# Layer 2's modulation products: from layer 1's MLP into the RWKV steps

**Profiler page.** One profiled execution on the slowest core, in us unless ns is written; L12 is line 12 of the kernel. 1 busy time (PEld: TensorE's weight loads), 2 busy tenths in 40 slices (PEclk: granted clock), 3 DMA queues, 4 the chain that ended last, 5 costly groups with the idle time before them and its releaser, 6 DMA issues. The chain is left out here.

```text
span 2652.4 us, 51702 instructions
## 1 busy us (share of the span) xinstructions
PE 2457.7 (93%) x21864; PEld 1973.0 (74%) x21864; DVE 1105.3 (42%) x2031; ACT 906.0 (34%) x1683; POOL 281.2 (11%) x275
## 2 busy tenths in 40 slices
PE   4999899998998888888999999989999999989999
PEld 2566579997576777776799985459999765559998
DVE  2243243333414567652433334534333334434444
ACT  1344243323213344441432323534333244433332
POOL 0000011100013334330110000001111000001111
PEclk7999999999999999999999999999999999999999
DMA  8533266664121000001666641126666212134331
GB/s 271 183 112 127 80 207 190 193 201 140 64 95 38 9 13 9 8 10 35 191 196 199 193 145 48 52 64 209 213 194 193 96 64 80 56 99 132 127 127 56
DMA packets 310245, 312.74 MB, mean 118 GB/s; under 512 B 14306, under 2 KB 308012, under 8 KB 309932
## 3 DMA queue, kind: packets, MB, share of 16 engines
q1 hardware_dynamic: 302784, 304.09, 35.9%
q10 hardware_dynamic: 7276, 5.95, 0.7%
HBM read 305.55 MB, written 4.46 MB: 117 GB/s over the span
## 5 line engine op out<-in xcount | busy, mean ns | idle before, releaser
L633 PE MATMUL psum<-parts 128*128 128x384 f32 x5376 | 958.4, 336 | 0.0
L633 PEld LDWEIGHTS psum<-parts 128*128 128x128 f32 x5376 | 929.2, 188 | 32.0 <-DVE xT L438 11.1
L700 ACT ACTIVATE parts<-slab 128x2048 fp32r<-128x2048 f32 x128 | 244.7, 1911 | 368.5 <-PE psum L633 368.5
L760 DVE TENSOR_TENSOR parts<-slab,parts 128x2048 fp32r<-128x2048 f32 x128 | 293.4, 2292 | 179.9 <-ACT parts L700 179.7
L752 POOL TENSOR_TENSOR parts<-room_mlp,parts 128x384 fp32r<-128x384 f32 x128 | 129.7, 1014 | 1895.2 <-DVE room_mlp L770 1895.2
L438 DVE SCALAR_TENSOR_TENSOR xT<-psum,mod,xT 128x128 f32<-128x128 f32 x320 | 118.0, 412 | 407.7 <-PE psum L633 280.8
L972 PE MATMUL psum<-hT,slab 128*128 128x384 f32 x512 | 184.9, 505 | 10.3 <-DVE hT L420 8.8
L770 DVE TENSOR_TENSOR room_mlp<-hT 128x384 f32<-128x384 f32 x128 | 74.4, 581 | 243.8 <-ACT hT L705 243.8
L705 ACT ACTIVATE hT<-psum 128x384 f32<-128x384 f32 x128 | 62.9, 491 | 325.4 <-PE psum L633 240.6
L972 PEld LDWEIGHTS psum<-hT,slab 128*128 128x128 f32 x512 | 94.1, 193 | 81.4 <-issue 23.4
L638 PE MATMUL psum<-parts 128*128 128x384 f32 x512 | 107.5, 368 | 25.8 <-DVE parts L760 23.5
(11 more groups left out here) (278 smaller groups left out, 3233.1 us busy)
## 6 DMA issues: line engine op xcount, KB each, us to landing
slab<-in_mlp_w SPq DMA_DIRECT2D x128, 1024.0 KB, 5.3
ada_slab<-in_ada_w SPq DMA_DIRECT2D x96, 1024.0 KB, 7.6
slab<-in_da_wqkv SPq DMA_DIRECT2D x24, 1024.0 KB, 5.5
slab<-in_rwkv_wrkv SPq DMA_DIRECT2D x12, 1024.0 KB, 5.3
slab<-in_da_wo SPq DMA_DIRECT2D x8, 1024.0 KB, 5.2
slab<-in_swa_wqkv SPq DMA_DIRECT2D x6, 1024.0 KB, 5.1
slab<-in_rwkv_wo SPq DMA_DIRECT2D x4, 1024.0 KB, 5.8
slab<-in_swa_wo SPq DMA_DIRECT2D x4, 1024.0 KB, 5.4
```

What stands on the lines that cost most here:

```text
L633: mm = nc.tensor.matmul(out, x(a), y(b), start=first and n == 0, stop=last and n == 2)
L700: nc.scalar.activation(w[:, r % 2, 0], slab[:, g % SLOTS], ACT.Copy).then_inc(sem("hi_ready"), 1)
L760: nc.vector.tensor_tensor(w[:, r % 2, 1], slab[:, (start + r) % SLOTS], w[:, r % 2, 0].bitcast(F32), ALU.subtract).then_inc(split_ready, 1)
```

**Old kernel.**

- Median of 3 executions: 2657.51 us (2656.6 to 2657.99)
- Span of the profiled execution: 2652.4 us
- PE busy: 2457.7 us (93%)
- DVE busy: 1105.3 us (42%)
- ACT busy: 906.0 us (34%)
- POOL busy: 281.2 us (11%)
- DMA, mean: 118 GB/s

**Task.**

```python
for i in range(DEPTH):
    kind = i % N_MIXERS
    sh_m_c, sc_m_c, g_m_c, sh_f_c, sc_f_c, g_f_c = modulation(c_ctx[None, :], ada_w[i], ada_b[i])
    sh_m_l, sc_m_l, g_m_l, sh_f_l, sc_f_l, g_f_l = modulation(c, ada_w[i], ada_b[i])
    h_ctx = adaln(x_ctx, sh_m_c, sc_m_c)
    h_lat = adaln(x_lat, sh_m_l, sc_m_l)
    ...
    x_ctx = x_ctx + g_m_c * o_ctx
    x_lat = x_lat + g_m_l * o_lat
    x_ctx = x_ctx + g_f_c * squared_relu_mlp(adaln(x_ctx, sh_f_c, sc_f_c), mlp_w1[i], mlp_w2[i])
    x_lat = x_lat + g_f_l * squared_relu_mlp(adaln(x_lat, sh_f_l, sc_f_l), mlp_w1[i], mlp_w2[i])
```

**Modification.** Layer 2's 24 modulation slabs become a phase of the slab ring between the RWKV projections and wo. Three slabs a step are multiplied (pe_ada) in bank G+3 ahead of the next step's first products, copied by ScalarE into a part of rstd (act_ada_rows), turned a step later into columns 448 and up of bank G+1 (pe_ada_turn) and taken by VectorE (dve_ada_take); the last group is made within the last step and turned behind it. wo's slabs are loaded once the modulation slabs leave the ring. Layer 1's MLP has no modulation work left; layers 0's and 2's keep it.

```diff
--- before.py
+++ after.py
@@ -251,6 +251,7 @@
 
 
 
+        ADA_TURN = {1: 1, 3: 2}
         ADA_GROUP = 6
         ADA_GROUPS = ADA_UNITS // ADA_GROUP
         FIRST_GROUP = 8
@@ -272,17 +273,17 @@
             mm.then_inc(sem("ada_free"), 1)
 
         def ada_load(sp, layer, it, s):
-            start_at(sp, "ada_free", layer * ADA_UNITS + s + 1 - ADA_SLOTS + it * ADA_GROUP)
+            start_at(sp, "ada_free", ADA_TURN[layer] * ADA_UNITS + s + 1 - ADA_SLOTS + it * ADA_GROUP)
             sp.dma_start(ada_slab[:, s % ADA_SLOTS], cols(I["ada_w"][layer], (it * ADA_GROUP + s) * SLAB))\
                 .then_inc(sem(f"ada_ready{s % ADA_SLOTS}"), 16)
 
         def ada_ready(eng, layer, it, s):
-            loads = (layer * ADA_UNITS + s) // ADA_SLOTS + 1
+            loads = (ADA_TURN[layer] * ADA_UNITS + s) // ADA_SLOTS + 1
             eng.wait_ge(sem(f"ada_ready{s % ADA_SLOTS}"), loads * 16 + it * (16 * ADA_GROUP // ADA_SLOTS))
 
         def ada_group(layer, it):
 
-            return FIRST_GROUPS + (layer - 1) * ADA_GROUPS + it
+            return FIRST_GROUPS + (ADA_TURN[layer] - 1) * ADA_GROUPS + it
 
         def first_load(sp, u):
 
@@ -335,7 +336,7 @@
 
         def ada_rows(act, layer, it, rows):
 
-            act.wait_ge(sem("ada_free"), layer * ADA_UNITS + ADA_GROUP + it * ADA_GROUP)
+            act.wait_ge(sem("ada_free"), ADA_TURN[layer] * ADA_UNITS + ADA_GROUP + it * ADA_GROUP)
             nc.scalar.activation(rows, psum[:, 6, 0:SLAB], ACT.Copy).then_inc(sem("rows_ready"), 1)
 
         def mod_cols(h):
@@ -594,6 +595,7 @@
 
             more = layer + 1 < DEPTH
             L = layer + 1
+            feeds = L in ADA_TURN
             start = phases[f"mlp{layer}"][0]
             runs = run_after[start - 1]
             taken, up_taken, sb, hb = base("acc_taken"), base("up_taken"), base("split_ready"), base("hid_ready")
@@ -617,7 +619,7 @@
                                     q, n = divmod(r + SLOTS, UNITS)
                                     slot = (start + r) % SLOTS
                                     sp.dma_start(slab[:, slot], mlp_slab(layer, i + q, n)).then_inc(slab_ready[slot], 16)
-                                if more and r < ADA_GROUP:
+                                if feeds and r < ADA_GROUP:
                                     ada_load(sp, L, i, r)
 
                         with sp.Fori(0, LAST) as i:
@@ -678,9 +680,9 @@
                                     mm.then_inc(run_done, 1)
                                     if stats and r > SLOTS:
                                         stat_pe(pe, 2 * (r - SLOTS) + j - 2, hT)
-                                if more and 1 <= r <= ADA_GROUP:
+                                if feeds and 1 <= r <= ADA_GROUP:
                                     ada_unit(pe, L, i, r - 1)
-                            if more:
+                            if feeds:
                                 ada_turn(pe, L, i, mod_rows)
                             if stats:
                                 for k in (KT - 2, KT - 1):
@@ -1696,6 +1698,7 @@
             order = (1, 2, 0)
             phase(f"rkv{layer}", [2] * 4 + [TT] * 4 + [2] * 4,
                   lambda u: cols(I["rwkv_wrkv"][0, order[u // 4]], (u % 4) * SLAB))
+            phase(f"ada{layer}", [1] * ADA_UNITS, lambda u: cols(I["ada_w"][layer + 1], u * SLAB))
             wo_phase(f"wo{layer}", I["rwkv_wo"][0])
 
         def rwkv(layer, following, room):
@@ -1727,7 +1730,7 @@
             pp = c(2, NCH, CH + 1)
             yT, tmp, inv, sq = c(TOK), c(TOK), c(TOK), c(TOK)
             odd_mask = c(2, 6, CH)
-            kn, sq2, vT = tmp, inv, sq
+            kn, sq2, vT, side_rows = tmp, inv, sq, rstd[:, 0:SLAB]
 
             def blocks_of(ap):
                 return ap.rearrange("p (b t) -> p b t", b=TT)
@@ -1838,6 +1841,9 @@
             TILES = 2 * KT + 4 * TT
             FIRST_R = KT + 4 * TT
             WIDE_K = 4
+            ada_name = f"ada{layer}"
+            ada_start = phases[ada_name][0]
+            ADA_SIDE = ADA_UNITS // KT
             proj_runs = run_after[start - 1]
 
 
@@ -1897,6 +1903,43 @@
                     if n >= FIRST_R:
                         yield 6.0 * (n - FIRST_R + 1)
 
+
+            def pe_ada(pe, i, G):
+
+                for s in range(ADA_SIDE):
+                    u = ada_start + ADA_SIDE * i + s
+                    has_slab(pe, u)
+                    for k in range(KT):
+                        strip = STRIP * (k % 4)
+                        mm = nc.tensor.matmul(psum[strip:strip + STRIP, G + 3, 0:SLAB],
+                                              cond_pad[:, k, CONDAT - 2 * s:CONDAT - 2 * s + STRIP], slab[:, u % SLOTS, k],
+                                              start=s == 0 and k < 4, stop=s == ADA_SIDE - 1 and k >= 4)
+                    mm.then_inc(run_done, 1)
+
+            def side_cols(G, h):
+                return psum[:, G + 1, 448 + 2 * ADA_SIDE * h:448 + 2 * ADA_SIDE * (h + 1)]
+
+            def pe_ada_turn(pe, i, G):
+                pe.wait_ge(sem("side_rows"), i + 1)
+                for h in range(2):
+                    mm = nc.tensor.matmul(side_cols(G, h), side_rows[:, h * P:(h + 1) * P], K["add_parts"][:, 0:2 * ADA_SIDE],
+                                          start=True, stop=True)
+                mm.then_inc(sem("side_turned"), 1)
+
+            def act_ada_rows(act, i, G):
+                act.wait_ge(run_done, proj_runs + TILES + ADA_SIDE * (i + 1))
+                nc.scalar.activation(side_rows, psum[:, G + 3, 0:SLAB], ACT.Copy).then_inc(sem("side_rows"), 1)
+
+            def dve_ada_take(dve, i, G):
+                dve.wait_ge(sem("side_turned"), i + 1)
+                w = 2 * ADA_SIDE
+                dst = mod[:, layer + 1, i * w:(i + 1) * w, :].rearrange("p (s h) g -> p h s g", h=2)
+                at = (layer + 1) * 48 + i * w
+                bias = ada_b[:, at:at + w].rearrange("p (s h) -> p h s", h=2)
+                for h in range(2):
+                    ins = nc.vector.tensor_tensor(dst[:, h], side_cols(G, h).rearrange("p (s g) -> p s g", g=2),
+                                                  bias[:, h].unsqueeze(2).to_broadcast([P, ADA_SIDE, 2]), ALU.add)
+                ins.then_inc(sem("side_taken"), 1)
 
             def pe_lora(st, i, b):
                 kind, z = divmod(i, 2)
@@ -1930,6 +1973,13 @@
                     t.wait("fin_ready", 1)
                     t.wait("yc_sq", 1)
                     t.inc("var", nc.tensor.matmul(bank(G + 2, TOK), K["blocks"], sq2, start=True, stop=True))
+                if t and not n and t.j == KT - 2:
+                    yield 22.0
+                    t.wait("tile_done", 1)
+                    pe_ada_turn(pe, KT - 2, t.G)
+                    pe_ada(pe, KT - 1, t.G)
+                if t and t.j == KT - 1:
+                    pe_ada_turn(pe, KT - 1, 4 - t.G)
                 if n:
                     G, b = n.G, n.b
                     yield 6.5
@@ -1967,6 +2017,14 @@
                             n.wait("s0_ready", 1)
                             if t:
                                 t.wait("tile_done", 1)
+                            if n.j == 1:
+                                pe.wait_ge(sem("rkv_taken"), TILES)
+                            if n.j > 1:
+                                pe_ada_turn(pe, n.j - 2, G)
+                            if n.j:
+                                pe_ada(pe, n.j - 1, G)
+                            if n.j > 1:
+                                pe.wait_ge(sem("side_taken"), n.j - 1)
                         else:
                             n.wait("a_ready", 1)
                             n.wait("tt_ready", 1)
@@ -1976,6 +2034,8 @@
                         for half_, (what, src, at_bank) in enumerate((("prod1", bT, 0), ("prod2", kTil, 2))):
                             if half_:
                                 n.wait("kt_ready", z + 1)
+                                if n.j:
+                                    pe.wait_ge(sem("side_rows"), n.j)
                                 if z:
                                     n.wait("cv_ready", 1)
                             for ch in range(NCH):
@@ -2176,6 +2236,10 @@
                     t.wait("var", 1)
                     t.link("gn_log", nc.scalar.activation(sq2, bank(G + 2, TOK), ACT.Ln, scale=1.0 / HD, bias=K["gn_eps"]))
                     t.inc("gn_std", nc.scalar.activation(sq2, sq2, ACT.Exp, scale=-0.5))
+                if t and not n and t.j == KT - 2:
+                    yield 22.0
+                    t.wait("tile_done", 1)
+                    act_ada_rows(act, KT - 1, t.G)
                 if n:
                     G, b = n.G, n.b
                     cum, pi = b["cum"], b["pi"]
@@ -2214,6 +2278,9 @@
                             n.wait("kk_max", 1)
                             n.link("kk_log", nc.scalar.activation(inv, inv, ACT.Ln))
                             n.inc("kk_std", nc.scalar.activation(inv, inv, ACT.Exp, scale=-0.5))
```

(20 more changed lines are left out.)

**Outcome.** The edit saved 0.99% of the run time.

The changed kernel takes 2629.98 us (median of 4 executions, 2629.3 to 2632.63) against 2657.06 us before: ratio 0.9901, 95% interval 0.9888 to 0.9914, 27.1 us less. The forecast was 2640 us, 2631 to 2650 us: faster, as forecast, but by more, and just outside the range.

A forecast was written before the change was run, and what follows sets the result against it. The prediction took TensorE to bound both places, without rest in layer 1's MLP and with waits on VectorE in the RWKV steps. From 2657.06 us, 28.5 us saved less 7 and 4 us gave 17.5 us less: 2640 us, range 2631 to 2650 us.

The forecast's parts named there:

- TensorE bounds the MLP and has waits in the steps: Layer 1's MLP and RWKV steps: TensorE busy 74.25 of 74.25 us a quarter, 43 to 44 of some 51 us a step.
- 28.5 us back from the MLP: Layer 1's MLP: losing 24 slabs at 1.07 us and four turns at 0.51 us saves 28.5 us.
- 1 us for each of the seven groups that meet the next step's opening, 7 us in all: RWKV steps: of 3.7 us a step, 0.8 to 0.9 us outlast TensorE's 2.87 us wait; charged 1.0 us, seven times.
- The slab loads meet almost no other traffic: RWKV steps: the modulation slab loads meet only 10 GB/s of traffic in a step.
- 4 us for the last group, its turn and the scaling: Behind the last RWKV step: no wait to fill, so 3 us, and 1 us more for turn and scaling.
- the slabs would be back in time: End of the RWKV stage: wo's first slabs come back in time.
- The way to a slower kernel: RWKV steps: filling gains nothing, eight groups cost 31 us against 28.5 us, giving 2660 us; slower by over 0.2%: 0.02.

**Why the kernel became faster, and by more than was forecast.**

The main cause is that layer 1's MLP lost TensorE work while TensorE was its limit, and that work went where TensorE had been waiting. The MLP went from 313.94 to 283.58 us, 30.4 us less, and every variant without that work in the MLP reads 283.2 to 283.8 us. With the modulation work taken out of the RWKV steps altogether, the profiled span was 2621.5 us against 2628.2 us; so about 7 us is the price of the new place and the rest is gain. (The medians, 2625.26 and 2629.98 us, say 5 us, but were taken on different occasions and their intervals against the kernel before overlap.)

**TensorE bounds the MLP and has waits in the steps: right.** It worked without a pause in the MLP's quarters, and in each step it stood for 2.8 us ahead of the decay products, until VectorE had made one of their operands.

**28.5 us back from the MLP: a little small.** It was taken from the busy time of the records (1.07 us a slab) and from a comparison with layer 3 whose loads end before the last quarter does. From start to start a slab with its modulation unit took 9.52 us and one without takes 8.32 us, so a unit costs 1.20 us; 24 of them are 28.8 us, and four turns of 0.51 us make it 30.8 us, against 30.4 us measured. An interposed group costs the rhythm of the products around it as well as its own time.

**1 us for each of the seven groups that meet the next step's opening, 7 us in all: the step that failed most.** The seven steps measured 0.4 us more. Six full steps took 307.37 us before, 306.80 us with no modulation work and 306.20 us in the changed kernel; step 0 grew from 50.14 to 51.72 us, of which about 0.9 us is a stretch of lower clock at its start that three variants with the same products in it did not have (50.36 to 50.86 us). Two things were left out of the sum. First, that the products overran the wait by some 0.4 us did not matter, because VectorE worked on without a pause and took the decay products only over 1 us after their end; and the new taking put VectorE itself back by 0.15 us in the step looked at, not by 0.4. Second, the wait had cost the clock: in the step looked at, TensorE was granted 0.53 of it after 2.9 us of standing still, and 48 decay products took 2.84 us; behind the modulation products it stayed at 1.00 and they took 1.55 us. In the kernel before, four of the seven steps ran these products at the lower pace; with no modulation work five of seven did. With the large loads cut away, so that only the groups' instructions remain, the six steps took 303.80 us, 3.0 us less than with no modulation work at all. The groups themselves thus shorten the steps, by 0.5 us each. Most of that is the clock's, by an estimate from single steps: with no modulation work, the five of the six steps that lost the clock took 51.14 to 51.27 us and the one that kept it 50.77 us, 0.44 us less than the five on average, which makes 2.2 us of the 3.0. The rest stays open: the steps with the wait filled took 50.55 to 50.82 us.

**"The slab loads meet almost no other traffic": true, and the wrong question.** TensorE's own instructions come by DMA. While three slabs land at about 346 GB/s, or just behind them, TensorE pauses for 0.3 to 1.2 us in most steps, and the profile names nothing that it waits for. The timeline of the changed kernel, just at the end of such a load:

```profile
959.50 0.28 PE L2166 MATMUL psum<-ada_slab,room 64*64 64x64 f32 x4
960.98 0.27 PE L2166 MATMUL psum<-ada_slab,room 64*64 64x64 f32 x1 [1.21 <-issue]
```

Without the 20 further slab loads these pauses vanish. The loads cost 2.4 us over six steps (306.20 against 303.80 us, with wo's loads cut too; 1.3 us against the variant that only reuses four slabs, one of whose steps holds a wait of 1.0 us for its gate weights). They eat much of what the filled wait gives. That it is instructions that TensorE waits for shows in the times of the DMA packets. The profile has a queue with instruction transfers of 16 KB, one every 4.7 us on average in these steps. The pause above ends at 960.98 us, 1.4 us after such a transfer has landed (958.47 us and 1.12 us long); the next step's ends at 1012.33 us, again 1.4 us after one. From 824 to 1290 us the eight traces hold 45 pauses of 0.25 us or more without a releaser, and each of them ends 1.2 to 1.6 us after a transfer landed. That the large loads are what makes a transfer late is shown by taking them away, not by a record: apart from one near 831 us, which the kernel before has too (1.6 us), only one pause is left with both kinds cut, of 0.8 us, and with no modulation work one of 0.4 us. So a pause can come without these loads too. The Trainium skill (Runtime: NRT & Kernel Launch, Instruction fetch mechanics) says that the sequencer streams its instructions through a DMA queue of its own in blocks of 16 KiB and that the cost is mostly hidden; here it was hidden for the most part only while no slabs were loading.

**4 us for the last group, its turn and the scaling: measured 6.4 us.** The group and what follows it cost 3.2 us (92.03 us to the MLP's logarithm with both loads cut, 88.81 us with no modulation work), near the forecast. The other 3 us come from wo's four slabs, which now load within the last step instead of long before it: a pause of 1.0 us without a releaser, then products at a lower granted clock, 0.72 of it from 1216 to 1222 us. With these loads cut to 8 KB each, 2.7 us of it went. The forecast had asked only whether the slabs would be back in time. Leaving the last group out agrees: three of the four loads then moved some 18 us forward, two pauses made 5.5 us together, and the end of the stage stayed at 95.2 us.

**The sum.** Forecast 28.5 - 7 - 4 = 17.5 us. By the traces 30.4 - 0.4 - 6.4 = 23.6 us, and 24.2 us between the spans with the two untouched stages, which differ by 1 to 2 us from trace to trace. The term for the seven groups was 6.6 us too dear and the MLP's 1.9 us too small; the last step's, 2.4 us too small, hid part of it. The medians differ by 27.1 us, and their interval reaches down to 22.9 us (0.0086 of 2657). The way to a slower kernel, each group at its full price, needs work beyond the wait: with each product made twice, the six steps grew by 2.6 us each and the kernel came to 2651.23 us, almost all the gain gone.

**What to carry to other kernels.**

Work that depends on nothing belongs in a wait of the engine that does it, not beside work that already fills that engine; size it to the wait, since the second helping costs its full time. Before charging what sticks out, look when the next engine would take the result, and whether the wait costs clock that the filler gives back. When the filler brings loads, ask also what they delay, down to the engines' own instructions, and where the loads of the phase behind now fall.

**What the runs showed of the hardware.**

- After a wait of 2.5 to 2.9 us ahead of short products, four of seven like steps ran 48 products in 2.84 us and three in 1.54 us; in the slow one looked at, TensorE was granted 0.53 of its clock for 2.9 us. With the wait filled all seven took 1.55 us, and so in every variant that filled it.
- Large loads at some 350 GB/s brought pauses of TensorE in code that doesn't repeat: in the changed kernel up to 1.2 us in a step, and 3.0 us in one piece where four such loads came in a row. They moved with the loads when those moved and went when the loads were cut, but for one of 0.8 us and the one at the start of step 0. Each ended 1.2 to 1.6 us after a 16 KB instruction transfer had landed. Here TensorE runs about 1380 matmuls a step, each instruction once.
- Matmuls on 32 columns put between products of 128 columns cost 1.20 us a unit where their records show 1.07 us.
